# A transformer kernel whose input also arrives transposed and whose first two key blocks take turns

## The edit

The host hands over the input a second time, transposed, and the five bulk transfers of it go straight to `xres`; the token rows come later, in two transfers. Each of the eight units of the first two key blocks is now run for block 0 and block 1 in turn, and the first unit comes in two halves, so that the first matmuls need two feature tiles. The norm's and other parameters come as one packed array instead of 14 small transfers and three transposes, and the gate's weights come packed too. ScalarE and VectorE split the first two units of the third block before they take up the results of the first two blocks. The lines removed are those of the kernel above and stand here as "...".

```diff
+def packed_rows(inputs):
+    par = np.zeros((P, 2 * P), np.float32)
+    for name, (r, k) in ROWS.items():
+        par[:, r:r + k] = inputs[name].reshape(k, P).T
+    return par
...
+        def features(q, k, n):
+            src = a["xt"][k * P:(k + n) * P].rearrange("(k p) t -> p k t", p=P)
+            sp.dma_start(xres[:, k:k + n], src).then_inc(x_landed[q], 16)
+        def first_keys(u, g):
+            load(a["gla_w_in"], UK * P * u, KEYW + g * NB, (2 * u + g) // SLOTS, (2 * u + g) % SLOTS)
+        def token_rows(j):
+            sp.dma_start(xtok[:, j], a["x"][j * P:(j + 1) * P]).then_inc(rows_landed[j], 16)
+        half = a["gla_w_in"][0:UK * P, KEYW:KEYW + NB].rearrange("(t p) n -> p t n", p=P)
+        features(0, 0, 2)
+        sp.dma_start(raw[:, 0, 0:2], half[:, 0:2]).then_inc(half_landed, 16)
+        features(1, 2, 2)
+        sp.dma_start(raw[:, 0, 2:4], half[:, 2:4]).then_inc(raw_landed[0], 16)
+        first_keys(0, 1)
+        features(2, 4, 4)
+        first_keys(1, 0)
+        first_keys(1, 1)
+        features(3, 8, 4)
+        first_keys(2, 0)
+        first_keys(2, 1)
+        features(4, 12, 4)
+        first_keys(3, 0)
+        token_rows(0)
+        first_keys(3, 1)
+        token_rows(1)
+        sp.dma_start(wg_raw[:], a["wg"].rearrange("p (t n) -> p t n", t=KT)).then_inc(wg_landed, 16)
+        sp.dma_start(par[:, KT:2 * P], a["par"][:, KT:2 * P]).then_inc(par_landed, 16)
...
+        def first_keys():
+            for u in range(4):
+                for g in range(2):
+                    n = 2 * u + g
+                    slot = n % SLOTS
+                    for t in range(UK):
+                        k = UK * u + t
+                        if t == 0:
+                            if n == 0:
+                                pe.wait_ge(lo_half, 1)
+                            else:
+                                pe.wait_ge(lo_done, n + 1)
+                        if t == 2 and n == 0:
+                            pe.wait_ge(lo_done, 1)
+                        if t % 2 == 0:
+                            pe.wait_ge(split_done, k // 2 + 1)
+                        for j in range(2):
+                            cols = slice(j * P, j * P + P)
+                            pe.matmul(bank(g, j), w_part(0, slot)[:, t, cols], taking_turns(xs[:, k]), start=(k == 0),
+                                      stop=False, skip_group_check=True)
+                            ins = pe.matmul(acc[:, g, j, 1], w_part(1, slot)[:, t, cols], taking_turns(xs[:, k, 0]),
+                                            start=False, stop=(k == KT - 1), skip_group_check=True)
+                    ins.then_inc(unit_used, 1)
         def first_norm():
             pe.wait_ge(diag_ready, 1)
...
             pe.wait_ge(const_done, 2)
             for j in range(TT):
                 ins = pe.matmul(M[0][:, 0, j * P:(j + 1) * P], ones[:], h[:, 0, j * P:(j + 1) * P], start=True, stop=True,
                                 skip_group_check=True)
             ins.then_inc(norm_mm, 1)
...
+        act.dma_start(par[:, 0:KT], a["par"][:, 0:KT]).then_inc(gain_landed, 16)
         act.wait_ge(const_done, 4)
         act.activation(xsum[:, 0:1], cst[:, 0:1], ACT.Copy)
...
+        def high(q, *pairs):
+            act.wait_ge(x_landed[q], 16)
+            for i in pairs:
+                for k in (2 * i, 2 * i + 1):
+                    ins = act.activation(xs[:, k, 0], xres[:, k], ACT.Copy, scale=prm("gla_norm", k))
+                ins.then_inc(hi_ready, 1)
+        act.wait_ge(gain_landed, 16)
+        high(0, 0)
+        act.wait_ge(half_landed, 16)
+        act.activation(w_part(0, 0)[:, 0:2], raw[:, 0, 0:2], ACT.Copy).then_inc(hi_half, 1)
+        high(1, 1)
+        act.wait_ge(raw_landed[0], 16)
+        act.activation(w_part(0, 0)[:, 2:4], raw[:, 0, 2:4], ACT.Copy).then_inc(hi_done, 1)
+        split_hi(0, 1)
+        high(2, 2, 3)
+        split_hi(0, 2)
+        split_hi(0, 3)
+        high(3, 4, 5)
+        split_hi(1, 0)
+        split_hi(1, 1)
+        high(4, 6, 7)
+        split_hi(1, 2)
+        split_hi(1, 3)
+        def first_evac():
             def token_squares(j):
...
+                act.wait_ge(rows_landed[j], 16)
                 own.done(act.activation(xsquare[:], xtok[:, j], ACT.Square, accum_out=xsum[:, j:j + 1]))
...
             token_squares(0)
...
+            split_hi(2, 0)
             token_squares(1)
...
             act.activation(rcol[:], xsum[:], ACT.Sqrt, scale=1.0 / D, bias=cst[:, 0:1]).then_inc(std_done, 1)
...
+            split_hi(2, 1)
+            gla_hooks("gk", 0)
+            split_hi(2, 2)
+            for g in range(2):
+                act.wait_ge(unit_used, 7 + g)
+                act.activation(corr[:, g], acc[:, g, :, 1], ACT.Copy).then_inc(corr_ready, 1)
+            split_hi(2, 3)
+            gla_hooks("gk", 1)
...
+        def low(*pairs):
+            for i in pairs:
+                dve.wait_ge(hi_ready, i + 1)
+                for k in (2 * i, 2 * i + 1):
+                    ins = dve.scalar_tensor_tensor(out=xs[:, k, 1], in0=xres[:, k], scalar=prm("gla_norm", k),
+                                                   in1=xs[:, k, 0].bitcast(F32), op0=ALU.mult, op1=ALU.subtract)
+                ins.then_inc(split_done, 1)
+        low(0)
+        dve.wait_ge(hi_half, 1)
+        dve.tensor_tensor(w_part(1, 0)[:, 0:2], raw[:, 0, 0:2], w_part(0, 0)[:, 0:2].bitcast(F32),
+                          ALU.subtract).then_inc(lo_half, 1)
+        low(1)
+        dve.wait_ge(hi_done, 1)
+        dve.tensor_tensor(w_part(1, 0)[:, 2:4], raw[:, 0, 2:4], w_part(0, 0)[:, 2:4].bitcast(F32),
+                          ALU.subtract).then_inc(lo_done, 1)
+        split_lo(0, 1)
+        low(2, 3)
+        split_lo(0, 2)
+        split_lo(0, 3)
+        low(4, 5)
+        split_lo(1, 0)
+        split_lo(1, 1)
+        low(6, 7)
+        split_lo(1, 2)
+        split_lo(1, 3)
+        def first_keys():
+            split_lo(2, 0)
             dve.wait_ge(std_done, 1)
             own.done(dve.reciprocal(rcol[:], rcol[:]))
             dve.wait_ge(const_done, 1)
             for j in range(TT):
                 ins = dve.tensor_scalar(h[:, 0, j * P:(j + 1) * P], ident[:], rcol[:, j:j + 1], None, ALU.mult)
             ins.then_inc(diag_ready, 1)
...
+            split_lo(2, 1)
+            gla_hooks("gk", 0)
+            split_lo(2, 2)
+            for g in range(2):
+                dve.wait_ge(corr_ready, g + 1)
+                dve.tensor_tensor(halves(z[:]), in_order(acc[:, g, :, 0]), in_order(corr[:, g]), ALU.add).then_inc(main_read, 1)
+                dve.wait_ge(main_read, g + 1)
+                if g == 0:
+                    dve.wait_ge(norm_mm, 1)
+                    dve.tensor_copy(rstd[:], M[0][:, 0]).then_inc(rstd_done, 1)
+                    dve.wait_ge(rstd_done, 1)
+                own.done(scaled(kT[:, 2 * g:2 * g + 2]))
+            split_lo(2, 3)
             parameters()
+            gla_hooks("gk", 1)
         def parameters():
...
+            dve.wait_ge(par_landed, 16)
...
+    arrays["in_xt"] = np.ascontiguousarray(arrays["in_x"].T)
+    tail = arrays["in_gla_w_in"][:, 2 * KEYW + 2 * VALW:]
+    arrays["in_wg"] = np.ascontiguousarray(tail.reshape(KT, P, RANK).transpose(1, 0, 2).reshape(P, KT * RANK))
+    arrays["in_par"] = packed_rows(inputs)
```

More of the change, by code:

```diff
@@ L202, in build @@
     par = at("par", [P, 2 * P])
-    stage = at("stage", [P, 2, P], offset=arena_g + 13 * KB)
     ident = at("ident", [P, P])
@@ L239, in build @@
     std_done, rstd_done, ssq_clear = sem("std_done"), sem("rstd_done"), sem("ssq_clear")
-    x_landed = [sem(f"x_landed{q}") for q in range(4)]
+    x_landed = [sem(f"x_landed{q}") for q in range(5)]
+    rows_landed = [sem(f"rows_landed{j}") for j in range(TT)]
+    half_landed, hi_half, lo_half = sem("half_landed"), sem("hi_half"), sem("lo_half")
     par_landed, wg_landed, tab_landed = sem("par_landed"), sem("wg_landed"), sem("tab_landed")
     const_done, zero_done = sem("const_done"), sem("zero_done")
-    gain_landed, par_mm, par_done, x_mm = sem("gain_landed"), sem("par_mm"), sem("par_done"), sem("x_mm")
+    gain_landed, par_done = sem("gain_landed"), sem("par_done")
     bias_mm, bias_copied, bias_out, skew_landed = (sem("bias_mm"), sem("bias_copied"),
@@ L252, in build @@
     rcol_mm, rcol_ready = sem("rcol_mm"), sem("rcol_ready")
-    x_kept, x_kept_act, diag_ready = sem("x_kept"), sem("x_kept_act"), sem("diag_ready")
+    diag_ready = sem("diag_ready")
     suffix_done, suffix_exp, dec_diff, dec_done = (sem("suffix_done"), sem("suffix_exp"),
@@ L582, in loop, with gemm @@
             return pe.Fori(lo, hi)
-        def gemm(b, units, g, x, ready, k0=0, mid=None, before=None, mid_unit=2, late=None):
+        def gemm(b, units, g, x, ready, k0=0, mid=None, late=None):
             if not (isinstance(b, int) and b < 2):
@@ L588, in gemm @@
             for u, (rnd, slot) in enumerate(units):
-                if before:
```

(61 more changed lines are left out.)

## The program it belongs to

```python
SEQ, D_MODEL = 256, 2048

def _rmsnorm(x, g):
    xf = x.astype(jnp.float32)
    y = xf * lax.rsqrt(jnp.mean(xf * xf, axis=-1, keepdims=True) + EPS)
    return (y * g.astype(jnp.float32)).astype(x.dtype)

def _gla_mixer(h, w_in, w_gate_up, b_gate, o_norm, w_out):
    proj = h @ w_in
    q, k, v, r, g_low = jnp.split(proj, [1024, 2048, 4096, 6144], axis=-1)
    log_a = jax.nn.log_sigmoid((g_low @ w_gate_up + b_gate).astype(jnp.float32)) / GLA_GATE_TEMP
    ...

def first_block(x, gla_norm, gla_w_in, ...):
    h = h + _gla_mixer(_rmsnorm(h, gla_norm[j]), gla_w_in[j], ...)
    ...
```

## Baseline

| | before |
|---|---|
| time, median of 3 runs | 2539.24 us (2538.81 to 2540.82) |
| profiled execution: its own time | 2539.22 us |
| its span in the profile | 2537.2 us |
| PE busy | 2524.5 us (100%) |
| DVE busy | 1807.2 us (71%) |
| ACT busy | 1332.2 us (53%) |
| DMA | 505.83 MB, mean 199 GB/s |
| weight copy to the high part (L915, ACT) | x944, mean 1059 ns |
| weight subtraction (L1259, DVE) | x944, mean 1241 ns |

### Profiler output for the unedited kernel

The page is one execution under the profiler, slowest core; times in us unless marked ns, Lnnn a source line. Parts: engine busy times, 40 slices in busy tenths (PEclk is TensorE's granted clock), DMA queues, the critical chain, the costliest instruction groups (busy, mean ns, idle before and its releaser), DMA issues.

```text
span 2537.2 us, 41222 instructions
## 1 busy us (share of the span) xinstructions
PE 2524.5 (100%) x14843; PEld 2298.3 (91%) x14843; DVE 1807.2 (71%) x2126; ACT 1332.2 (53%) x1598; POOL 78.1 (3%) x81
## 2 busy tenths in 40 slices
PE   9999999999999999999999999999999999999998
PEld 8899999999999999998989999999999898898997
DVE  7668877667666678866797666666889666575665
ACT  6547555444444455544675555555554444454444
POOL 1000020000000002200000000000100000000000
PEclk9999999999999999999999999999999999999999
DMA  7764666666666666776456666666666666666665
GB/s 233 211 197 150 207 199 199 205 195 204 201 200 201 201 200 196 220 217 191 153 188 202 202 203 200 199 198 203 194 199 221 209 200 203 203 199 201 197 207 166
DMA packets 462940, 505.83 MB, mean 199 GB/s; under 512 B 17963, under 2 KB 415544, under 8 KB 462712
## 3 DMA queue, kind: packets, MB, share of 16 engines
q1 hardware_dynamic: 461548, 502.83, 63.7%
q10 hardware_dynamic: 1292, 1.65, 0.2%
HBM read 502.31 MB, written 3.68 MB: 199 GB/s over the span
## 4 chain that ended last, share of the span: by engine, by line
PE 99%; DVE 0%; ACT 0%; issue 0%; POOL 0%; ACTq 0%; POOLq 0%; DVEq 0%
PE acc L599 53%; PE acc L601 26%; PE acc L615 6%; PE acc L617 6%; PE acc L616 6%; PE misc L746 0%; PE misc L867 0%; PE misc L731 0%; PE misc L648 0%; PE misc L700 0%; PE misc L748 0%; PE misc L853 0%; PE misc L838 0%; PE misc L846 0%; PE misc L668 0%
## 5 line engine op out<-in xcount | busy, mean ns | idle before, releaser
L1259 DVE TENSOR_TENSOR wsp<-raw,wsp 128x1024 fp32r<-128x1024 f32 x944 | 1160.8, 1241 | 511.1 <-ACT wsp L915 478.4
L599 PE MATMUL acc<-xs,wsp 128*128 128x512 f32 x4224 | 1390.3, 383 | 1.0 <-issue 1.0
L915 ACT ACTIVATE wsp<-raw 128x1024 fp32r<-128x1024 f32 x944 | 994.7, 1059 | 673.2 <-PE acc L601 412.3
L601 PE MATMUL acc<-xs,wsp 128*128 128x256 f32 x4224 | 1151.3, 273 | 0.0
L599 PEld LDWEIGHTS acc<-xs,wsp 128*128 128x128 f32 x4224 | 798.4, 189 | 112.8 <-issue 1.6
L601 PEld LDWEIGHTS acc<-xs,wsp 128*128 128x128 f32 x4224 | 810.9, 192 | 0.6
L599 PE MATMUL acc<-hs,wsp 128*128 128x512 f32 x1536 | 504.2, 382 | 0.0
L601 PE MATMUL acc<-hs,wsp 128*128 128x256 f32 x1536 | 418.7, 273 | 0.0
L599 PEld LDWEIGHTS acc<-hs,wsp 128*128 128x128 f32 x1536 | 290.3, 189 | 40.4
L601 PEld LDWEIGHTS acc<-hs,wsp 128*128 128x128 f32 x1536 | 294.9, 192 | 0.0
L926 ACT ACTIVATE corr<-acc 128x512 f32<-128x512 f32 x203 | 121.3, 598 | 286.1 <-PE acc L601 285.8
(11 more groups left out here) (242 smaller groups left out, 1469.0 us busy)
## 6 DMA issues: line engine op xcount, KB each, us to landing
raw<-in_w_in SPq DMA_DIRECT2D x224, 512.0 KB, 4.5
raw<-in_mlp_w_up SPq DMA_DIRECT2D x128, 512.0 KB, 4.1
raw<-in_mlp_w_down SPq DMA_DIRECT2D x128, 512.0 KB, 4.6
raw<-in_w_mlp_up SPq DMA_DIRECT2D x128, 512.0 KB, 3.9
raw<-in_w_mlp_down SPq DMA_DIRECT2D x128, 512.0 KB, 4.4
raw<-in_gla_w_in SPq DMA_DIRECT2D x96, 512.0 KB, 4.3
raw<-in_gla_w_out SPq DMA_DIRECT2D x32, 512.0 KB, 4.4
raw<-in_w_out SPq DMA_DIRECT2D x32, 512.0 KB, 4.2
```

Of the source, the lines that this page charges most:

```text
L599: pe.matmul(bank(g, j), w_part(0, slot)[:, t, cols], taking_turns(x[:, k0 + k]), start=start, stop=False, skip_group_check=True)
L601: ins = pe.matmul(acc[:, g, j, 1], w_part(1, slot)[:, t, cols], taking_turns(x[:, k0 + k, 0]), start=False, stop=stop, skip_group_check=True)
L915: act.activation(w_part(0, slot), raw[:, slot], ACT.Copy).then_inc(hi_done, 1)
L1259: dve.tensor_tensor(w_part(1, slot), raw[:, slot], w_part(0, slot).bitcast(F32), ALU.subtract).then_inc(lo_done, 1)
```

## On the chip

Run time stayed within half a per cent, up by 0.21%.

The kernel became slower: 2545.27 us (13 runs, 2543.71 to 2546.30) against 2539.19 us before, a ratio of 1.0021 with a 95% interval of 1.0014 to 1.0028 (the two medians divided give 1.0024).

The account below looks back on a forecast made before the run. TensorE was taken to bound the kernel; about 4 us gained on the first two key blocks would be swallowed by the transfer and ScalarE chain, leaving 0 to 0.5 us later: 2539.4 us, between 2536.0 and 2542.0.

Parts of the forecast that it names:

- The gain ahead of it: First two key blocks on TensorE: matmuls start near 7 us and end near 30 instead of 33.8, worth about 4 us.
- The chain: Transfers, ScalarE, VectorE before the gate projection: it starts at 34.5 to 35 us, 0 to 0.5 us later than before.
- its first term: Transfer queue: the third block's first weight unit lands near 27.5 us, with about 9.4 MB at near 390 GB/s.
- nothing behind it: After the gate projection's start: nothing changes, so no time is gained or lost there.
- The strongest way to the other side: Transfers run faster than taken, the chain is over by 31 us, time falls to 2536 us; chance of faster 0.07.
- One reading: TensorE, before the change: nearly all the time it does not spend in matmuls lies before 12 us.

## Looking back

### Why the prediction was wrong

The prediction had the time unchanged, at 2539.4 us: about 4 us gained on the first two key blocks, and lost again to a chain of transfers and ScalarE work that the gate projection behind them waits for. The kernel took 2545.27 us. The main cause of the slower time is a wait of 5.8 us of TensorE between the second key block and the first norm, and the fall of its clock that follows it. Together they let the third block start 5.6 us later than before (43.76 against 38.17 us); behind that point the old and the new kernel need the same 2499 us.

- **The gain ahead of it was right.** The prediction had matmuls beginning near 7 us and the first two key blocks over near 30. The trace has 6.23 and 29.88 us, with the last of these matmuls 4.1 us sooner than before (29.61 against 33.74). A key block's sums are not what anyone behind was waiting for.
- **The chain was right, its first term too small.** The prediction saw that ScalarE takes the third block's first weight unit ahead of the second token square, and that root, diagonal and gate weights follow. It let that unit land near 27.5 us, as 9.4 MB at 390 GB/s. It landed at 30.3 us and was copied at 30.34. The rate was nearly right: by the slices of the DMA view, 9.2 MB had moved by 27.5 us. But the unit was not among the first 9.4 MB to arrive: the slices add up to that near 28.2 us. The trace has its landing in 16 parts, the first at 28.34 us and the last at 30.27, and by then ten of the 16 parts of the unit issued next had landed as well. Bytes issued behind the unit had moved ahead of its last ones, so the sum of the bytes ahead gave the earliest moment, not the landing. That term was 2.8 us too small, and the gate projection began at 37.50 instead of 34.5 to 35 us.
- **The step that was missing: the clock.** That a gate projection starting about where it did before would change "nothing behind it" took for granted that it would still last 3.9 us. The fall of the clock was a term put at nothing, without a reason. Behind the idle time the projection took 6.42 us at a mean granted clock of 0.58. With both waits filled by matmuls of constants, it took 3.94 us at the same starting time, and the kernel's time fell from 2545.27 to 2542.71 us. By the prediction's own times TensorE idles most of the way from 30 to 34.5 us, and it did not ask what the engine would do afterwards. The Trainium skill, "TensorE: Matmul & The Clock Gate", section "What's actually happening", says that "the default state is throttled, and activity releases the throttle"; the trace agrees, with 1.00 before the wait, 0.58 behind it and 1.00 again from the third block on.
- **The two add up.** 2.8 us of landing and 2.5 us of clock are 5.3 of the 5.9 us between 2539.4 and 2545.27.
- **The strongest way to the other side did not come.** It was that faster transfers end the chain by 31 us; the unit landed later than forecast, not sooner.
- **One reading was off and did no harm.** Not nearly all of the time that TensorE is not busy lies before 12 us: of 12.7 us before the change, 4.2 lie ahead of 11.75 us and 7.5 behind 2528 us, at the very end. The change moves only the start.

That the wait is one of order was shown by moving instructions alone: with both token squares, the root and the gate weights ahead of the third block's weight copies, the same transfers gave 2538.40 us. The second rows had landed near 27 us, and only the unit that stood ahead of them in ScalarE's list had not. With the unit issued ahead of the second rows the time was 2541.76 us, and with an eighth of the token rows 2539.18 us. What the change could be worth, if nothing waited, was not measured: the best trace had the third block 1.7 us sooner than before, but with most token rows left out, and its median time, 2539.18 us, was that of the kernel before.

Not tested by itself: the packed parameters and the turns of the two blocks. No trace shows a wait at either; TensorE's waits between the units of the two blocks, 0.31 and 1.25 us, were made good by the early start.

### What to carry to other kernels

Work that ends sooner helps only if what comes next is ready sooner; before an early start is counted, follow the chain of the next stage, and look at which late transfer an in-order engine has been put behind. A wait of the matmul engine is to be priced twice where the clock falls behind it: once as idle time, and once as the next work at half the rate. Of a full transfer queue, bytes ahead divided by its rate give the earliest landing, not the likely one; what must come on time belongs ahead of the bulk, or the engine behind it should do first what is already there.

### What the runs showed of the hardware

How much idle time the clock takes without falling differs from trace to trace. Two short waits of 0.86 and 1.11 us left the projection at 3.94 us (granted clock 1.00) with an eighth of the token rows, and at 5.41 us (0.71) with 24 filling matmuls; with both token squares ahead of the weight copies, a wait of 1.96 us made it 5.53 us (0.69). In that last trace the clock fell only when the engine was at work again: it was 1.00 in the wait and in the first 1.26 us behind it, and 0.51 from 32.80 to 36.20 us. With only the first wait filled, times ranged over 2.2 us (2542.16 to 2544.39); with both filled, over 1.0 us.

The kernel before has a lower clock too, in some of its executions: of 63, 37 took 2538.66 to 2539.24 us and 26 took 2540.06 to 2541.36. Where the mean granted clock is on record, it is 0.998 in 18 of 23 of the longer ones and 0.999 or 1.000 in all 27 of the shorter. The traced execution is one of the shorter, so no trace shows where that clock falls; differences of a microsecond between medians are to be read with this in mind.

The queue did not deliver a unit when the bytes ahead of it were through: the 512 KB issued at 19.0 us landed in 16 parts from 28.34 to 30.27 us, the last 2 us after the slices add up to 9.4 MB. The Trainium skill, "DMA: Bandwidth & Descriptors", section "Queues, rings and completion order", says that completion is not first in, first out for an issuing engine; the trace agrees, as ten of the 16 parts of the unit issued next landed before the last of this one. No run here shows which of the 16 engines was last.
